# A two-layer trunk on eight cores: the own-token projections of layer 1 in plain float32 on 32-column tiles, and layer 1 laid out as 4 column quarters x 32 tokens

## The chip, the cores and the metric

One Trainium2 chip, eight cores, one launch. Each core computes its own 32 of the 256 tokens to the end; the first layer it computes for the 128 tokens that its own ones attend to (and keys and values for 128 more), so there is no exchange between cores. The metric is the device time in microseconds of the slowest of the eight cores. TensorE does the matrix products, VectorE (DVE) and ScalarE (ACT) the rest, GpSimd (POOL) issues gathers, SyncE (SP) issues weight loads.

## What is computed

```python
for layer in range(2):
    if layer == 0:   # differential attention: qkv [2048 x 6144], w_o [2048 x 2048]
        h = h + diff_attention(rms_norm(h, a_norm), a_w_qkv, ..., a_w_o, rel_bias)
    else:            # sliding window, 32 query heads of 64, 4 key heads, learned sinks
        h = h + sliding_window_attention(rms_norm(h, b_norm), k_sh, v_sh, b_w_q, ..., b_w_o, rel_bias)
    # PEER: q = x @ w_query [2048 x 2048]; 8 heads x 2 halves x 128 sub-keys; the best 16 x 16
    # pairs of a head give 16 experts: out = sum_k gate_k * gelu(u[e_k] . x) * v[e_k]
    h = h + peer(rms_norm(h, ffn_norm[layer]), peer_w_query[layer], sub_keys[layer], u[layer], v[layer])
    if layer == 0:
        k_sh, v_sh = shared_kv(h, kv_norm, kv_w, kv_k_norm)   # kv_w [2048 x 512]
```

Everything is float32. A token picks 8 x 16 = 128 experts per layer, and each one costs a row of `u` and a row of `v` of 2048 numbers (8 KB).

## The kernel before

**The ring.** All weights and expert rows pass through `raw`, eight slots of one unit; a unit is 128 partitions x 2048 float32 (1 MB). `RING_ORDER` fixes the order of all units: qkv, o0, pq0 (w_query of layer 0), experts 0, kv (4 units), bq (w_q of layer 1, 16), o1 (w_o, 16), pq1 (w_query of layer 1, 16), experts 1. Unit n goes to slot n % 8 and may be loaded when unit n - 8 is freed (`freed`, `wait_free`). SP issues the weight units (L1024), POOL the gathers of expert rows (L925), each in that order.

**A projection** (`project_act`, `project_dve`, `project_pe`) reads each weight unit in two pieces of 1024 columns. ACT copies a piece to float32r (`whi`, L311), DVE subtracts for the rest (`wlo`, L318, which frees the raw piece), and TensorE does three products of 512 columns (L373 to L375: hi x hi, hi x lo, lo x hi) per 128 rows of the contraction, accumulating a group of 512 output columns over 128 tokens. `whi` and `wlo` have three buffers (`SPLITS`). A unit is thus 2 pieces on ACT, 2 on DVE and 12 products. In the layer-1 projections bq, o1 and pq1 the 128 rows of the token tile are the core's own 32 tokens four times over (`pick` copies them, L419 and L1481).

**Attention of layer 1** is written into `bq_beside` and `o1_beside`: after each bq group of 512 columns come the norm of its query heads (`piece_square` to `piece_out`), the scores of one key head (L697), softmax, transposition (L735) and weighting (L755), and the operand of o1 (L770, L774).

**The second PEER** scores its sub-keys behind each of the four pq1 groups (`sub_turn_*`, `sub_scores_*`, L783 to L809). The 128 partitions are 4 copies of 32 tokens. Each copy takes half of the ranks of four heads, so a partition picks for 4 heads with 8 ranks each: 32 slots. The 19 steps up to the expert numbers of the first head (`select_step`, `IDX_STEPS`, L844 to L891) stand in `query_beside` between the pieces of pq1.

**Experts** (`experts_order`, `experts_pool`, `experts_dve`, `experts_act`, `experts_pe`): for each slot POOL gathers one row of u and one of v per partition (a unit each). DVE takes the product of the u rows with x (L944), four steps of selection for the next heads stand behind each slot, ACT takes gelu for four slots (L973) and makes a 128 x 128 matrix `diag` per slot (L967), in layer 1 from `copies`, which adds the four copies up. TensorE multiplies it with the v rows, four products of 512 columns (L990), into four banks. A u slot is freed by DVE, a v slot by TensorE. `experts_end` adds the result (L996), SP stores 32 rows (L1027).

Of the kernel before, what the change touches and what calls it, by code (L numbers as in the profile page):

```python
# [18 lines left out]
F32 = mybir.dt.float32  # L19
# [26 lines left out]
PH = 8  # L46
# [15 lines left out]
WEIGHTS = [("qkv", 3 * D // NB), ("o0", D // NB), ("pq0", D // NB), ("kv", 1), ("bq", D // NB), ("o1", D // NB), ("pq1", D // NB)]  # L62
# [12 lines left out]
def pieces_order(name):  # L75


    order = [(g, x) for g in range(GROUPS[name]) for x in range(PIECES)]
    if name == "o1":
        half = PIECES // 2  # L80
        order[:2 * PIECES] = [(g, first + x) for first in (0, half) for g in range(2) for x in range(half)]
    return order
# [14 lines left out]
RING_ORDER, PIECE0, GROUP0, GROUPS, RING_AT = [], {}, {}, dict(WEIGHTS), {}  # L97
_piece = _group = 0
for _name, _n in WEIGHTS:
    PIECE0[_name], GROUP0[_name] = _piece, _group  # L100
    if _name == "o0":
        for _q in range(KVH):
            RING_AT["bias", _q] = len(RING_ORDER)
            RING_ORDER.append(("bias", _q))
    for _i in range(_n * PIECES // 2):
        RING_AT[_name, _i] = len(RING_ORDER)
        RING_ORDER.append((_name, _i))
    _piece += _n * PIECES
    _group += _n
    if _name.startswith("pq"):  # L110
        _layer = int(_name[2])
        for _kind, _k in experts_order(SLOTS[_layer]):
            RING_AT[_kind + str(_layer), _k] = len(RING_ORDER)
            RING_ORDER.append((_kind + str(_layer), _k))
# [3 lines left out]
for _unit, (_name, _) in enumerate(RING_ORDER):  # L118
    _at = _unit % RING, "bias" if _name == "bias" else _name in PIECE0
# [14 lines left out]
PICKED = (PH, PH // 2)  # L134
RANKS = (TOPK, TOPK // 2)
SHARES = ([(slice(0, P), slice(0, TOPK))],
          [(slice(c * OWN, (c + 1) * OWN), slice(c % 2 * RANKS[1], (c % 2 + 1) * RANKS[1])) for c in range(COPIES)])
# [3 lines left out]
def build(nc, d):  # L141
    ctx = ExitStack()
    with ctx:
# [78 lines left out]
        with ExitStack() as c:  # L222
            peer0 = selection_buffers("_0", PICKED[0], SLOTS[0], c)
            h_own = sb("h_own", [P, D], c=c)
            g_own = sb("g_own", [P, D], c=c)
        with ExitStack() as c:
            with ExitStack() as c2:
# [3 lines left out]
                piece1 = sb("piece1", [P, 2, NB], c=c2)  # L231
                squares1 = sb("squares1", [P, NB], c=c2)
                qT1 = sb("qT1", [P, HEADS, OWN], c=c2)
# [30 lines left out]
        scored1, s1_min, p1_ready, p1_normed, p1_turned, pt1_ready, pv1_done, o1_hi, o1_lo = map(  # L264
# [1349 lines left out]
```

## Time and profile before

| | us |
|---|---|
| median of 3 runs | 1689.97 (1665.03 to 1691.85) |
| span of the profiled execution, slowest core (core 3) | 1678.3 |
| spans of the eight cores | 1651.8 to 1678.3 |
| last product of experts 0 ends | 1258.5 |
| last products of kv end | 1287 |
| first gather of experts 1 is issued | 1455.3 |
| last products of pq1 end | 1465 |
| last product of experts 1 ends | 1673.7 |

The profile gives the span of each core from its first to its last instruction; the median of the runs is 11.7 us above the slowest span, and what lies around a span is taken to be that much. All positions in time below are in us from the span's start on core 3.

### The profile page before, as it was taken

How to read it: one execution, taken by the hardware profiler on the slowest of the kernel's cores; microseconds unless marked ns; L12 is line 12 of the kernel's file. 1: busy time of each engine (PE TensorE's matmuls, PEld its weight loads, DVE VectorE, ACT ScalarE, POOL GpSimd, SP SyncE). 2: the span in 40 equal slices, each digit the busy share in tenths (PEclk: the TensorE clock that was granted, in tenths of full speed). 3: DMA queues.
4: the chain of work that ended last, by engine and by line, in shares of the span. 5: the costliest groups of instructions: out<-in, count | busy, mean ns of one | idle time of the engine just before them, and what ended most of it. 6: DMA issues, size and time to landing. Idle time of an engine off the chain costs nothing.

```text
span 1678.3 us, 11244 instructions; the slowest of 8 cores (1651.8 to 1678.3 us)
## 1 busy us (share of the span) xinstructions
PE 1231.2 (73%) x3784; PEld 715.0 (43%) x3784; DVE 937.5 (56%) x1455; ACT 480.4 (29%) x804; POOL 452.2 (27%) x378
## 2 busy tenths in 40 slices
PE   5999996899665766675676576576668879837677
PEld 3788885577422222232232232232226657612232
DVE  4955547798865665433333333333327778785532
ACT  4734442677412011100000000000016767521100
POOL 1000025000334433533433443443400000224441
PEclk9888897999878887977887888787899999957889
DMA  9984463289699999999999999999997869579997
GB/s 295 301 298 168 161 184 107 102 273 339 229 332 341 337 339 340 331 342 337 339 338 335 341 336 340 338 339 335 342 332 242 286 211 323 168 272 329 343 334 256
DMA packets 69096, 488.13 MB, mean 291 GB/s; under 512 B 8240, under 2 KB 8384, under 8 KB 10416
## 3 DMA queue, kind: packets, MB, share of 16 engines
q0 software_dynamic: 48976, 346.58, 61.2%
q1 hardware_dynamic: 20064, 140.85, 25.0%
q8 instruction: 30, 0.49, 0.1%
q14 instruction: 26, 0.21, 0.0%
HBM read 486.34 MB, written 1.05 MB: 290 GB/s over the span
## 4 chain that ended last, share of the span: by engine, by line
PE 37%; DMA 36%; DVE 11%; issue 9%; ACT 4%; POOL 2%; SPq 1%; another core or an unknown queue 1%; DVEq 0%; ACTq 0%
DMA raw<-in_u,idx 31%; PE ps L990 15%; PE ps L373 7%; PE ps L374 6%; PE ps L375 6%; DVE wlo L318 4%; DMA raw<-in_qkv 3%; POOL raw L925 2%; DMA raw<-in_v,idx 2%; ACT whi L311 2%; DVE raw L944 1%; ACT diag L967 1%; DVE s_sb L626 0%; PE ps L797 0%
## 5 line engine op out<-in xcount | busy, mean ns | idle before, releaser
L990 PE MATMUL ps<-raw,diag 128*128 128x512 f32 x1280 | 649.4, 668 | 359.4 <-ACT diag L967 339.6
L944 DVE CUSTOM_DVE_ANT_0 raw<-raw,xg 128x2048 f32<-128x2048 f32 x160 | 366.6, 2291 | 491.4 <-DMA raw<-in_u,idx 491.2
L990 PEld LDWEIGHTS ps<-raw,diag 128*128 128x128 f32 x1280 | 269.7, 216 | 737.9 <-issue 411.7
L318 DVE TENSOR_TENSOR wlo<-raw,whi 128x1024 fp32r<-128x1024 f32 x264 | 336.5, 1289 | 150.1 <-ACT whi L311 148.4
L925 POOL DMA_INDIRECT raw<-in_v,idx x160 | 223.3, 1396 | 513.2 <-PE ps L990 482.3
L311 ACT ACTIVATE whi<-raw 128x1024 fp32r<-128x1024 f32 x264 | 277.1, 1057 | 212.8 <-PE ps L375 203.4
L373 PE MATMUL ps<-whi,hT 128*128 128x512 f32 x656 | 281.0, 428 | 47.9 <-DVE wlo L318 44.7
L374 PE MATMUL ps<-wlo,hT 128*128 128x512 f32 x656 | 269.4, 411 | 0.0
L375 PE MATMUL ps<-whi,hT 128*128 128x512 f32 x656 | 269.1, 410 | 0.0
L925 POOL DMA_INDIRECT raw<-in_u,idx x160 | 184.0, 1150 | 296.5 <-DVE idx L891 238.8
L373 PEld LDWEIGHTS ps<-whi,hT 128*128 128x128 f32 x656 | 130.8, 199 | 99.3 <-DVE wlo L318 50.7
L375 PEld LDWEIGHTS ps<-whi,hT 128*128 128x128 f32 x656 | 130.8, 199 | 30.4
L374 PEld LDWEIGHTS ps<-wlo,hT 128*128 128x128 f32 x656 | 131.2, 200 | 25.7 <-issue 1.0
L967 ACT ACTIVATE diag<-ident,w 128x128 f32<-128x128 f32 x128 | 41.0, 390 | 347.7 <-DVE w L937 339.9
L973 ACT ACTIVATE ga<-ua,rstd 128x4 f32<-128x4 f32 x40 | 11.9, 297 | 405.3 <-DVE ua L944 405.3
L1052 POOL DMA_DIRECT2D raw<-bias_rows x32 | 16.7, 529 | 162.8 <-DVE wlo L318 162.8
L1057 POOL DMA_DIRECT2D g_row<-in_g_kv x1 | 0.6, 595 | 120.6 <-DVE xg L404 120.6
L417 PE MATMUL ps<-ident,xg 128*128 128x128 f32 x80 | 16.0, 339 | 21.2 <-DVE xg L404 20.2
L967 ACT ACTIVATE diag<-copies,w 128x128 f32<-128x128 f32 x32 | 10.3, 390 | 65.9 <-DVE w L937 62.5
L424 ACT ACTIVATE hT<-ps 128x512 fp32r<-128x512 f32 x28 | 16.5, 589 | 42.0 <-PE ps L417 42.0
L417 PEld LDWEIGHTS ps<-ident,xg 128*128 128x128 f32 x80 | 11.6, 172 | 26.4 <-issue 12.7
L429 DVE TENSOR_TENSOR hT<-ps,hT 128x512 fp32r<-128x512 f32 x28 | 19.1, 684 | 3.8 <-ACT hT L424 3.8
(177 smaller groups left out, 581.4 us busy)
## 6 DMA issues: line engine op xcount, KB each, us to landing
raw<-in_qkv SPq DMA_DIRECT2D x48, 1024.0 KB, 19.4
raw<-in_o SPq DMA_DIRECT2D x32, 1024.0 KB, 6.1
raw<-in_pq SPq DMA_DIRECT2D x32, 1024.0 KB, 8.0
raw<-in_bq SPq DMA_DIRECT2D x16, 1024.0 KB, 6.4
raw<-bias_rows POOLq DMA_DIRECT2D x32, 128.0 KB, 3.2
raw<-in_kv SPq DMA_DIRECT2D x4, 1024.0 KB, 13.9
raw<-in_u,idx POOLq DMA_INDIRECT x160, 12.9
raw<-in_v,idx POOLq DMA_INDIRECT x160, 16.8
```

What stands on the lines that cost most here:

```text
L311: nc.scalar.activation(whi[:, s % SPLITS, :], piece_raw(name, n), ACT.Copy).then_inc(hi_done, 1)
L318: nc.vector.tensor_tensor(wlo[:, s % SPLITS, :], piece_raw(name, n), whi[:, s % SPLITS, :].bitcast(F32), ALU.subtract).then_inc(lo_done, 1)
L373: nc.tensor.matmul(out, x_hi, w_hi, start=(k == 0), stop=False)
L374: nc.tensor.matmul(out, x_hi, w_lo, start=False, stop=False)
L375: last = nc.tensor.matmul(out, x_lo, w_hi, start=False, stop=(k == KC - 1))
L417: last = nc.tensor.transpose(turned_bank(c)[:, x, :], src[:, k * P:(k + 1) * P], ident[:, :])
L429: nc.vector.tensor_tensor(hT[:, 4 * c:4 * c + 4, 1, to], turned_bank(c), hT[:, 4 * c:4 * c + 4, 0, to].bitcast(F32), ALU.subtract).then_in ...
L925: g.indirect_dma_start(raw[:, unit % RING, :], None, d[kind + str(layer)], bass.IndirectOffsetOnAxis(ap=peers[layer]["idx"][:, k:k + 1], a ...
L944: nc.vector.tensor_tensor_reduce(out=rows, in0=rows, in1=xg[:, :], scale=1.0, scalar=0.0, op0=ALU.mult, op1=ALU.add, accum_out=b["ua"][:, ...
L967: nc.scalar.activation(b["diag"][:, x, :], spread[:, :], ACT.Copy, scale=b["w"][:, j * G + x:j * G + x + 1]).then_inc(diag_ready, 1)
L990: last = nc.tensor.matmul(ps[:, q, :], peers[layer]["diag"][:, k % G, :], raw[:, unit % RING, q * NB:(q + 1) * NB], start=(k == 0), stop=( ...
L1052: g.dma_start(bias(q)[s::SKEW], src).then_inc(bias_in[q], 16)
```

## The change

Everything up to the end of experts 0 is left as it was, but for four small loads of a row of gains (`g_last`) on POOL ahead of the first gathers. From there on:

- bq, o1 and pq1 are no longer split in hi and lo. A unit is now 128 rows of the weight with all 2048 columns (`as_rows`; for pq1 `as_halves`: two blocks of 128 rows with 4 x 256 columns). TensorE takes it from `raw` as it landed, in float32: four products with the 128 x 32 operand of the own tokens, one per quarter of the columns, each into its own 32 partitions of one bank (`own_unit_pe`, L802 of the new kernel). The last product frees the slot (`own_used`).
- Layer 1's residual `h_own`, norms, queries and end result are laid out as 4 column quarters x 32 tokens on the partitions. A quarter of w_query's columns is two heads, so a partition picks for 2 heads with all 16 ranks: again 32 slots.
- Attention runs after all of bq, in one go (`attend1`), with the o1 units of a key head (4) behind the operand of that head.
- pq1 is streamed in two halves: the first 8 units give head 0 of each partition, the second 8 head 1. Selection for head 0 stands between them on DVE.
- x for the u products is spread over the four copies by TensorE (`xs_spread_pe`), gains come from `g_last`.
- In experts 1 `diag` is 128 x 32, and the four products of a slot go to four groups of 32 partitions of one bank.

```diff
+OWN_WEIGHTS = ("bq", "o1", "pq1")
+OWN_UNITS = D * D // (P * UNIT)
...
         def freed(unit):
...
             if name in PIECE0:
                 return lo_done, PIECE0[name] + 2 * i + 2
+            if name in OWN0:
+                return own_used, OWN0[name] + i + 1
...
+        def own_unit_pe(pe, name, u, to, operand, k0, blocks, n):
+
+            unit = RING_AT[name, u]
+            wait_landed(pe, unit)
+            rows = raw[:, unit % RING, :].rearrange("p (k g n) -> p k g n", k=blocks, n=n)
+            for x in range(blocks):
+                for g in range(COPIES):
+                    last = nc.tensor.matmul(ps[quadrant(g), to, 0:n], operand(k0 + x), rows[:, x, g, :],
+                                            start=(k0 + x == 0), stop=(k0 + x == KC - 1))
+            last.then_inc(own_used, 1)
...
         def experts_pe(pe, layer):
...
                 for q in range(QUARTERS):
-                    last = nc.tensor.matmul(ps[:, q, :], peers[layer]["diag"][:, k % G, :], raw[:, unit % RING, q * NB:(q + 1) * NB],
+                    to, width = (ps[:, q, :], P) if layer == 0 else (ps[quadrant(q), V1_BANK, :], OWN)
+                    last = nc.tensor.matmul(to, peers[layer]["diag"][:, k % G, 0:width], raw[:, unit % RING, q * NB:(q + 1) * NB],
...
+            for q in range(QUARTERS):
+                g.dma_start(g_last[quadrant(q), :], quarter(d["g_ffn1"], q).to_broadcast([OWN, NB])).then_inc(g_last_in, 16)
             experts_pool(g, 0)
             g.wait_ge(psc_done, 4)
             g.dma_start(subk[:, :, :], d["subk"][1]).then_inc(subk_in, 16)
-            g.wait_ge(xg_ready, QUARTERS * S_BQ)
-            g.dma_start(g_row[:, :], d["g_ffn1"].to_broadcast([P, D])).then_inc(g_in, 16)
             experts_pool(g, 1)
...
+            mean1_dve(v)
+            inverse1_dve(v, link)
+            pq1_take_dve(v, 0)
+            for step in range(IDX_STEPS):
+                select_step(v, 1, 0, step, mark, marked)
+            pq1_take_dve(v, 1)
+            v.wait_ge(xg1_ready, QUARTERS)
             experts_dve(v, 1, mark, marked)
-            for q in range(QUARTERS):
-                experts_end(v, 1, q, h_own, slice(0, OWN))
+            own_end(v)
...
+            def bq_units():
+                for u in range(OWN_UNITS):
+                    if u % 4 == 0:
+                        pe.wait_ge(bq_op, u // 4 + 1)
+                    own_unit_pe(pe, "bq", u, BQ_BANK, lambda k: bqT[:, k, :], u, 1, NB)
+                    if u == OWN_UNITS - 3:
+                        piece_turn(pe, K1)
+
+            def o1_units(kvh):
+                pe.wait_ge(o1_op, kvh + 1)
+                for u in range(4 * kvh, 4 * kvh + 4):
+                    own_unit_pe(pe, "o1", u, O1_BANK, lambda k: o1T[:, k, :], u, 1, NB)
+
+            def attend1():
+                for kvh in range(KVH):
+                    scores1_pe(pe, kvh)
+                for kvh in range(KVH):
+                    turn1_pe(pe, kvh)
+                    weigh1_pe(pe, kvh)
+                    if kvh >= 1:
+                        o1_units(kvh - 1)
+                o1_units(KVH - 1)
+
+            def pq1_units(half):
+                for u in range(HALF_UNITS):
+                    own_unit_pe(pe, "pq1", half * HALF_UNITS + u, PQ1_BANKS[half], lambda k: pq1T[:, k % 4, k // 4, :], 2 * u, 2, HALF)
+                    if half == 0 and 2 <= u < 2 + COPIES:
+                        xs_spread_pe(pe, u - 2)
+                    if half == 0 and u == HALF_UNITS - 1:
+                        sum1_pe(pe)
+                    if half == 1 and u == 1:
+                        half_turn_pe(pe, 0)
+                    if half == 1 and u == 2:
+                        half_scores_pe(pe, 0)
...
-            project_pe(pe, "bq", own, quarters_turned(pe, S_BQ), bq_beside)
-            project_pe(pe, "o1", o1_tile, lambda c: pe.wait_ge(o1_lo, c + 1), o1_beside)
-            project_pe(pe, "pq1", next_tile, quarters_turned(pe, S_PQ1), query_beside(1, S_PQ1))
-            query_end(1)
+            own_pe(pe)
+            bq_units()
+            piece_turn(pe, Q1)
+            attend1()
+            xs_turn_pe(pe)
+            pe.wait_ge(pq1_op, 1)
+            pq1_units(0)
+            pq1_units(1)
+            half_turn_pe(pe, 1)
+            half_scores_pe(pe, 1)
             experts_pe(pe, 1)
```

TensorE's queue, before, in the bq group in which the first key head is weighted (L373 to L375 are the three products of a split piece, L735 the transposition of the probabilities, L755 the weighting, L697 the scores):

```order
L497 MATMUL ps<-ident,piece 128x32 x4
L735 MATMUL ps<-ident,s 128x128 x2
...
L373 MATMUL ps<-whi,hT 128x512
L374 MATMUL ps<-wlo,hT 128x512
L375 MATMUL ps<-whi,hT 128x512
L755 MATMUL ps<-pT,v 64x128 x2
...
L697 MATMUL ps<-kT,qT 128x128 x2
```

The same work now, from the own tokens' residual (L828) over bq and attention to the first two key heads' o1 units (L802 are the products of `own_unit_pe`, L522 and L524 the turned keys and queries, L727 the scores, L766 and L779 what L735 and L755 were):

```order
L828 MATMUL ps<-h,pick 32x512 x4
L802 MATMUL ps<-raw,bqT 32x512 x56
L522 MATMUL ps<-ident,k1d 128x128 x4
L802 MATMUL ps<-raw,bqT 32x512 x8
L524 MATMUL ps<-ident,piece 128x128 x4
L727 MATMUL ps<-kT,qT 128x128 x8
L766 MATMUL ps<-ident,s 128x128 x2
L779 MATMUL ps<-pT,v 64x128 x2
...
L802 MATMUL ps<-raw,o1T 32x512 x16
```

Attention has moved from between the bq and o1 pieces to a stretch of its own with no projection beside it on TensorE until the first operand of o1 is there.

DVE's queue, before, from the expert numbers of the first head to the first slots of experts 1 (L833 takes a group of pq1, L318 is a split, L944 the u product, L896 to L905 the gates):

```order
L891 SCALAR_TENSOR_TENSOR idx<-sel 32x8 x4
L318 TENSOR_TENSOR wlo<-raw,whi 128x1024
L833 TENSOR_SCALAR pqr<-ps,rstd 128x512
...
L833 TENSOR_SCALAR pqr<-ps,rstd 128x512
L944 ISA raw,ua<-raw,xg 128x2048
L944 ISA ua 128x1
```

And now, from the residual of attention (L1405) on (L851 spreads x, L877 takes a half of pq1, L945 to L991 are the selection, L1036 is the u product):

```order
L1405 TENSOR_TENSOR h_own<-h_own,ps 128x512
L1408 TENSOR_TENSOR xs<-h_own,g_last 128x512
L851 COPY xg<-ps 128x512 x4
L864 TENSOR_SCALAR means<-ps 128x1
L873 RECIPROCAL rstd<-means 128x1
L877 TENSOR_SCALAR pqr<-ps,rstd 128x256
L945 MAX st<-sc 128x8 x2
...
L991 SCALAR_TENSOR_TENSOR idx<-sel 128x16
L877 TENSOR_SCALAR pqr<-ps,rstd 128x256
L1036 ISA raw,ua<-raw,xg 128x2048
```

No split stands between the steps of the selection any more, and the expert numbers of head 0 come before DVE waits for the second half of pq1.

## Rows read from the trace of the kernel before

**Rows 1.** Spans and granted TensorE clock of the cores
```profile
core 3: 1678.3 us, clock 0.859
core 4: 1651.8 us, clock 0.877
```
**Rows 2.** Core 3 by stretch: PE, PEld, DVE, ACT, POOL busy (x), clock, DMA share, GB/s
```profile
1270.00:1288.00 18.00, 16.78 (x88) 13.29 (x86) 15.46 (x22) 10.82 (x15) 0.00 (x0) 1.00 0.72 238
1288.00:1318.00 30.00, 27.58 (x116) 20.38 (x116) 24.05 (x27) 22.32 (x28) 0.00 (x0) 1.00 0.80 263
1318.00:1345.00 27.00, 21.08 (x93) 14.80 (x92) 20.45 (x37) 21.86 (x35) 0.00 (x0) 1.00 0.77 255
1345.00:1384.00 39.00, 31.16 (x140) 21.90 (x139) 29.50 (x45) 26.53 (x42) 0.00 (x0) 0.96 0.64 221
1384.00:1436.00 52.00, 49.42 (x219) 38.35 (x218) 44.90 (x47) 39.45 (x49) 0.00 (x0) 1.00 0.98 324
...
1440.00:1456.00 16.00, 14.24 (x60) 9.85 (x60) 15.76 (x35) 9.21 (x11) 0.75 (x1) 1.00 0.00 1
1456.00:1480.00 24.00, 11.89 (x55) 9.34 (x54) 12.05 (x17) 8.61 (x12) 9.62 (x9) 0.78 0.89 288
1480.00:1500.00 20.00, 1.85 (x3) 0.84 (x4) 19.62 (x52) 4.02 (x8) 5.26 (x4) 0.50 0.80 284
1500.00:1525.00 25.00, 21.46 (x40) 9.12 (x39) 15.55 (x43) 1.81 (x6) 10.68 (x9) 0.79 0.80 259
1525.00:1650.00 125.00, 82.45 (x163) 34.44 (x162) 59.92 (x102) 13.33 (x31) 51.95 (x41) 0.81 0.99 339
1650.00:1668.00 18.00, 17.83 (x42) 7.46 (x41) 2.46 (x3) 1.69 (x5) 4.06 (x3) 1.00 0.90 315
```
**Rows 3.** Weight loads issued by SP, in order of time: start us, us over all of them
```profile
1384.35 48.55 SPq L1024 DMA_DIRECT2D raw<-in_pq  x16
```
**Rows 4.** DMA issues of the page: KB each, median us to landing
```profile
raw<-in_bq SPq DMA_DIRECT2D x16, 1024.0 KB, 6.4
```
**Rows 5.** PE in order of time: products side by side, and four of experts 0
```profile
332.93 0.64 PE L554 MATMUL ps<-raw,pick 128*32 128x256 f32 x8
...
1254.83 3.67 PE L990 MATMUL ps<-raw,diag 128*128 128x512 f32 x8 [2.13 <-DMA raw<-in_v,idx]
```
**Rows 6.** Groups of ACT from 1287 to 1470: busy us, mean ns, idle before
```profile
L718 ACT ACT_TABLE_LOAD x3 | 3.8, 1283 | 0.1
L719 ACT ACTIVATE s<-s,mx 128x128 f32<-128x128 f32 x8 | 3.1, 387 | 0.0
...
L718 ACT ACTIVATE es<-sink,mx 128x1 f32<-128x1 f32 x8 | 2.3, 287 | 0.6 <-DVE mx L711 0.6
...
L719 ACT ACTIVATION_READ_ACCUMULATOR s<-s,mx 128x1 f32 x8 | 1.5, 187 | 0.0
```
**Rows 7.** The chain of waits: norm of queries, selection, experts 1, the end
```profile
1348.84 0.67 DVE piece L1270
1349.54 0.63 ACT squares L453
...
1436.16 0.48 DVE st L844 x2
...
1526.79 14.78 DMA raw<-in_u,idx
...
1544.46 5.47 PE ps L990 x8
...
1551.39 14.62 DMA raw<-in_u,idx
...
1659.74 13.99 PE ps L990 x32
```
**Rows 8.** The first gather of experts 1 on POOL, in order of time
```profile
1455.25 1.84 POOL L925 DMA_INDIRECT raw<-in_u,idx  x1 [189.44 <-DVE idx L891]
```
**Rows 9.** The page's costliest groups: DVE's splits of weight pieces
```profile
L318 DVE TENSOR_TENSOR wlo<-raw,whi 128x1024 fp32r<-128x1024 f32 x264 | 336.5, 1289 | 150.1 <-ACT whi L311 148.4
```

More of the change, by code:

```diff
@@ L75, in pieces_order @@
 def pieces_order(name):
[L78 to L82, printed above, removed]
+    return [(g, x) for g in range(GROUPS[name]) for x in range(PIECES)]
 def last_piece(name, g):
@@ L131 @@
 STEPS_PER_PIECE = 2
[L134 to L137, printed above, removed]
+PICKED = (PH, PH // COPIES)
 FIRST_GROUP = 2
@@ new lines, in bq_operand_act, with own_pe, own_act @@
+        def bq_operand_act(a, c):
+            a.wait_ge(bq_turned, c + 1)
+            nc.scalar.copy(bqT[:, 4 * c:4 * c + 4, :].rearrange("p k t -> p (k t)"), ps[:, 4 + c, 0:4 * OWN]).then_inc(bq_op, 1)
+        def own_pe(pe):
+            pe.wait_ge(h_ready, QUARTERS)
+            for g in range(COPIES):
+                last = nc.tensor.matmul(ps[quadrant(g), OWN_BANK, :], pick[:, 0:OWN], quarter(h, g), start=True, stop=True)
+            last.then_inc(own_picked, 1)
+        def own_act(a):
+            a.wait_ge(own_picked, 1)
+            nc.scalar.copy(h_own[:, :], ps[:, OWN_BANK, :]).then_inc(own_ready, 1)
@@ new lines, in xs_turn_pe, with pq1_operand_act, xs_spread_pe @@
+        def xs_turn_pe(pe):
+            pe.wait_ge(xs_ready, 1)
+            for x in range(4):
+                last = nc.tensor.transpose(ps[:, XS_BANK, x * P:(x + 1) * P], xs[:, x * P:(x + 1) * P], ident[:, :])
+            last.then_inc(xs_turned, 1)
+        def pq1_operand_act(a):
+            a.wait_ge(xs_turned, 1)
+            nc.scalar.copy(pq1T[:, :, :, :].rearrange("p x g t -> p (x g t)"), ps[:, XS_BANK, :]).then_inc(pq1_op, 1)
+        def xs_spread_pe(pe, g):
+            last = nc.tensor.matmul(ps[:, SPREAD_BANKS[g], :], copies[quadrant(g), :], xs[quadrant(g), :], start=True, stop=True)
+            last.then_inc(xs_spread, 1)
@@ new lines, in half_turn_act, with half_scores_pe @@
+        def half_turn_act(a, half):
+            a.wait_ge(pq_turned, 4 + half + 1)
+            nc.scalar.copy(peer1["pqT"][:, half, 0:2, :].rearrange("p x t -> p (x t)"), ps[:, 4 + 2 * half, 0:HALF]).then_inc(pqT_ready, 1)
+        def half_scores_pe(pe, half):
+            pe.wait_ge(pqT_ready, 4 + half + 1)
+            pe.wait_ge(subk_in, 32)
+            for x in range(2):
+                last = nc.tensor.matmul(ps[:, 5 + 2 * half, x * P:(x + 1) * P], peer1["pqT"][:, half, x, :], subk[:, x, :],
+                                        start=True, stop=True)
+            last.then_inc(psc_done, 1)
@@ L903, in select_step @@
             else:
-                for part, ranks in SHARES[layer]:
-                    last = nc.vector.tensor_scalar(b["gates"][part, slots], b["gate"][part, head, ranks], b["ginv"][part, head:head + 1],
-                                                   None, ALU.mult)
-                mark(last)
+                mark(nc.vector.tensor_scalar(b["gates"][:, slots], gate, b["ginv"][:, head:head + 1], None, ALU.mult))
         def steps_behind(layer, slot):
@@ L1361, in _ @@
[L1361 to L1378 removed]
+                    bq_gain_dve(v, x - 3)
```

603 lines of the change are left out of this document (267 added, 336 removed).

## The prediction

> **What bounds the kernel now.** I read the spans of the cores first, then the table of stretches, the order of the issues, the chain of waits, and single rows of TensorE. The cores end within 27 us of each other, core 3 last at a granted clock of 0.859 [rows 1]; the sum below is for core 3. The change touches nothing before the end of experts 0 at 1258.5 that takes time there (four loads of 64 KB wait with POOL for the first expert numbers), so only the last 420 us count.
>
> In these the reader is to compare the columns of DMA share and GB/s [rows 2]. In the steady part of experts 1 (1525 to 1650) the 16 DMA engines are busy for 0.99 and move 339 GB/s: a unit of 1.049 MB costs 3.09 us, and nothing but fewer bytes could make that faster. In pq1 (1384 to 1436) the share is 0.98 at 324 GB/s, 3.24 us a unit; SP issues its 16 loads within 48.55 us, 3.21 us apart [rows 3]. So pq1 is already at what the DMA gives. The rest is not: bq and o1 run at 263, 255 and 221 GB/s, from 1440 to 1456 nothing moves at all, and the start of experts 1 gets 288, 284 and 259 GB/s [rows 2]. Where the DMA is not full, ACT, DVE and TensorE pass hi and lo pieces to each other (TensorE busy 27.58 of 30 us, DVE 24.05, ACT 22.32), with layer 1's attention written in between; in the hole of 16 us DVE is busy for 15.76 us, with the selection of the first head, for which the first gather waits until 1455.25 [rows 8]. The chain of waits confirms the steady part: a gather's 14.78 us, TensorE's 5.47, and the next gather 24.6 us after the first, which is 8 units of 3.07 us [rows 7].
>
> The change moves no fewer bytes: 48 units of own projections and 64 of experts, as before. What it can win is the holes.
>
> **The price of a unit on TensorE.** Before, a unit is 12 products and four splits. Now it is four float32 products of 512 columns (or eight of 256). One such product is two records in the trace; a slot of experts 0 with eight records takes 3.67 us at full clock, 5.47 us at the clock of 0.81 in experts 1 [rows 5, 7]. If the four products, each on its own 32 columns of the array, run side by side, a unit costs a quarter of that, 0.92 to 1.4 us. The trace holds this very form once: L554 of layer 0's attention multiplies with 128 x 32 operands into four groups of 32 partitions, 256 columns each, and its eight records end 0.64 us after the first starts [rows 5]. One after the other they would take half of 3.67, 1.8 us. They do run side by side. I take 0.9 us for a unit at full clock, and 1.8 where the clock is halved; 3.67 is the other bound, for the rival below. DMA brings one unit per 3.2 us, so TensorE is hidden at all but the last bound.
>
> With rows 2 on the clock: after 13 us with little on TensorE the granted clock is 0.50 (1.2 of 2.4 GHz) from 1480 to 1500. The Trainium skill ("TensorE: Matmul & The Clock Gate", Part 1) says the same as a rule: an array left idle falls to half its clock, and it speaks against this change, which leaves TensorE idle two thirds of the time. By that rule a unit costs 1.8 us rather than 0.9: still under 3.2, so the sum would grow only by 0.9 us where TensorE's last unit is exposed (the first of bq, the last of bq, of o1 and of experts 1), some 4 us. The measured range below holds it.
>
> **The terms, hole by hole.**
> - bq and o1, 1288 to 1384: 30 x 263 + 27 x 255 + 39 x 221 = 23.4 MB in 96 us [rows 2]. At 324 GB/s they take 72.2: **-23.8 us**.
> - 1440 to 1456, no traffic: head 0 is now selected between the halves of pq1, while eight units (25.7 us) of the second half arrive. Before, the selection lasts from 1436.16 to 1455.25 [rows 7, 8], 19.1 us, of which ten splits of 1.29 [rows 9] are 12.9; without them 6.2, and with the waits between its steps I take 8. The scores come after the third unit of the half, at 10 us; 10 + 2 + 8 = 20 is under 25.7. **-16 us**. If the selection takes the whole 19.1, 5 us come back.
> - start of experts 1, 1456 to 1525: 24 x 288 + 20 x 284 + 25 x 259 = 19.1 MB; at 339 they take 56.2 of 69: **-12.8 us**. DVE has now 2 heads to pick for rather than 4 and has the first one done, and the v slots are freed by a TensorE that is 4 times as fast. Bounds: 0 and -12.8; I take all of it, since a term below gives a part back.
> - 1650 to 1668 at 315 rather than 339 GB/s [rows 2]: **-1.3 us**.
> - The tail: the last row of v lands at about 1668, the last products end at 1673.7, because TensorE is four slots behind (32 records in 13.99 us [rows 7]). Four side by side take 0.9 to 1.8 us: **-4.3 us**. The end (residual, four stores) stays at 4.5 us.
> - kv, 1270 to 1287, is bound by TensorE (16.78 us busy of 18 [rows 2]); the four turns of the bq operand have a quarter of the columns: **-2 us**, bound 0.
>
> What comes back:
> - At the start of bq eight units have landed. The ninth load can go only when TensorE has used the first, and lands 6.4 us later [rows 4]; a stream has one each 3.2. **+3.2 us**, and up to 6.
> - Attention of layer 1 stands alone after bq. From the last bq unit come take, square, mean, root, scale, turn, copy, scores and the first minimum: nine steps of about 0.65 us, as the two in rows 7, and a table load of 1.28 [rows 6], 7.1 us. Then ACT's order asks for the exponentials of three key heads (2 x (0.287 + 0.387 + 0.187) = 1.72 us each and a load of 1.28 [rows 6]) and three copies of about 0.4 before the first o1 operand: 7.6. With some twenty hand-offs of 0.1 about 16.5 us. What hides it is the ring: eight o1 units take 25.7 us, and the ninth must be asked for 6.4 us before that runs out, at 19.3. **0 us**, with under 3 us to spare; bounds 0 and, for a chain of 30 us, +10.
> - Residual, turn and copy ahead of pq1 are 3.5 us, behind o1's last unit, hidden by the ring in the same way: 0.
> - The first u rows go by POOL one after another and DVE starts them behind the second half of pq1: **+3 us**, from 0 to the 12.8 of above.
>
> Sum: -23.8 - 16 - 12.8 - 1.3 - 4.3 - 2 + 3.2 + 3 = -54.0 us. Counted the other way round: the ninth bq unit lands at 1293.3, 39 further units of 3.21 bring pq1 to 1418.5, 64 of 3.09 the last v row to 1616.3, plus 3, 1.3 for the last slot and 4.5: 1625. The two agree within a microsecond. The span goes from 1678.3 to 1624; with the 11.7 us that lie around it, 1636, against the median of 1690 (ratio 0.968). About 2% (34 us) is what a measurement of this kernel can tell from no change, so this counts as faster.
>
> One rule would give more: the Trainium skill ("DMA: Bandwidth & Descriptors", opening table) puts the limit of the memory at about 358 GB/s per core, by which a unit is an estimated 2.93 us and the end some 20 us earlier. No stretch of rows 2 comes near it: 339 GB/s is at a share of 0.99, and the row decides.
>
> **Rivals.**
> - *The holes come back as other holes.* For: the attention chain has only 3 us to spare, and experts 1 lost 12.8 us at its start before, too, with DVE busy for 19.62 of 20 us. A chain of 30 us (+10), a selection that isn't covered (+5 to +16) and a start as slow as before (+10) give 1661 to 1672. Against: each of them is an engine's work counted above with a cover. Within 2%.
> - *Weights cannot be streamed at 324 GB/s in bq and o1.* If the loads there keep 263 GB/s, 3.99 us a unit, 40 units cost 31 us more: 1667. Against: pq1 gets 324 with the same loads [rows 2, 3].
> - *The column tiles don't overlap on long products, so TensorE is the bound: slower.* A unit costs 3.67 us at full clock, and 48 of them 176 us, from 1285 to 1461; with the attention alone on the path (16.5) and the turn ahead of pq1 (3.5) 1481, against 1465 before. That is 16 us more, and nothing of the start or tail is won: 1706; at the clock of experts 1, 5.47 us a unit, it would be 1792. It makes the kernel slower from 3.3 us a unit on, and by over 2% from 4.0. Against it stands L554 [rows 5].
>
> **How the numbers follow.** The forecast, 1636, has 0.79, with a range of its own of 1606 to 1656: below by 30 for no hole at all after kv (-6), weights at 3.09 us (-5), a full 19 us for the other cores, which end up to 27 us ahead of core 3 [rows 1], as the lowest of the three runs (1665) does; above by 20 for units at half the clock (+4), a chain that sticks out (+10) and 6 of the start. The holes that come back have 0.13, slow weights 0.04, the serial tiles 0.04, half of it above 1724. The range of 8 in 10 is 1604 to 1662. Faster by over 2% (below 1656): 0.80, the forecast's own share and a little of the first rival's. Within: 0.16. Slower: 0.04.
>
> **What would show it.** In the changed profile: the eight records of an own unit end about 1 us after the first starts; SP issues bq's last eight, o1's and pq1's loads about 3.2 us apart and without a pause of over 5 us; DMA share above 0.95 from 1293 on, also between 1410 and 1440; the first gather is issued before the last pq1 unit lands; the last gather lands near 1617 and the last products end within 2 us of it. The forecast is wrong if own units take over 3.2 us, if SP's issues pause during attention, if POOL waits for the expert numbers with the DMA empty, or if the steady part of experts 1 no longer runs at 339 GB/s.

## The result, and the profile after

| | before | after |
|---|---|---|
| median of 6 runs, us | 1688.72 (1665.03 to 1691.85) | 1609.16 (1604.31 to 1635.2) |
| ratio of undisturbed runs, 95% interval | | 0.9664 [0.9633, 0.9694] |

The kernel is 3.4% faster; the forecast was 1636 us and a ratio of 0.968. In some executions of either kernel the cores of one die run at a lower clock and the time is some 1.5% longer; the ratio leaves these out, which is why it is nearer to one than the quotient of the medians.

All readings below are for the stage behind experts 0: on each core the positions are counted from the end of experts 0's last product, and the median over the cores is taken (for the landings over those cores, four to eight, whose trace has all of them). (In the profiled execution of after cores 4 and 5 came 30 us late to that point. From there they are like the others.)

| us from the end of experts 0 | before | after | difference |
|---|---|---|---|
| ninth bq load issued | 25.1 | 26.4 | +1.3 |
| last bq unit landed | 59.7 | 55.4 | -4.3 |
| last pq1 unit landed | 181.1 | 152.9 | -28.2 |
| first u rows landed | 205.1 | 156.5 | -48.6 |
| last v rows landed | 402.6 | 350.6 | -52.0 |
| last product ended | 408.9 | 352.5 | -56.4 |
| end of the span | 413.5 | 356.7 | -56.8 |

So half of the gain lies ahead of the last pq1 unit, 20.4 us between it and the first u rows (24.0 before, 3.6 now), and the rest in the stream of experts 1 (3.4) and behind the last rows (4.8).

The table of stretches of after, core 0 (its experts 0 end at 1244.6), with the columns of [rows 2]:

```profile
1240.00:1277.00 37.00, 32.03 (x178) 19.71 (x178) 18.66 (x32) 13.25 (x26) 0.00 (x0) 0.91 0.64 227
1277.00:1302.00 25.00, 14.37 (x68) 2.30 (x68) 0.00 (x0) 0.59 (x1) 0.00 (x0) 0.59 1.00 323
1302.00:1318.00 16.00, 7.68 (x44) 4.06 (x44) 7.84 (x37) 8.40 (x31) 0.00 (x0) 0.61 1.00 343
1318.00:1350.00 32.00, 21.67 (x136) 4.07 (x128) 0.00 (x0) 1.35 (x5) 0.00 (x0) 0.71 1.00 350
1350.00:1399.00 49.00, 34.69 (x268) 12.30 (x268) 12.82 (x42) 3.44 (x7) 3.69 (x4) 0.64 0.99 338
1399.00:1425.00 26.00, 3.64 (x22) 1.61 (x14) 21.82 (x50) 5.11 (x7) 12.65 (x10) 0.50 0.99 328
1425.00:1550.00 125.00, 40.01 (x176) 5.84 (x176) 47.16 (x51) 8.61 (x31) 47.41 (x41) 0.53 0.99 342
1550.00:1590.00 40.00, 13.09 (x60) 1.70 (x56) 14.10 (x14) 2.62 (x10) 11.60 (x10) 0.54 0.99 336
1590.00:1602.00 12.00, 5.80 (x24) 0.69 (x24) 0.69 (x1) 0.00 (x0) 0.00 (x0) 0.50 0.45 173
```

The last but one column is the one to read. From 1277 to 1590 it is never under 0.99; in [rows 2] the same work has 0.80, 0.77, 0.64 and 0.00. TensorE works 40.01 of 125 us in experts 1 and its granted clock is 0.53 there; nobody waits for it. What is left is the first row, kv: 37 us at 227 GB/s, since the ring is full of loads that TensorE cannot yet use.

SP's loads in order of time, core 0 (start, us over all of them), answering to [rows 3]:

```profile
1226.58 50.59 SPq L1120 DMA_DIRECT2D raw<-in_bq  x16
1278.39 48.27 SPq L1120 DMA_DIRECT2D raw<-in_o  x16
1328.81 47.45 SPq L1120 DMA_DIRECT2D raw<-in_pq  x16
```

bq, o1 and pq1 now go at nearly one pace, 3.2 to 3.4 us a load (bq with the pause before its ninth). The ninth bq unit landed at 1277.14 and the last pq1 unit at 1398.75: 39 units in 121.6 us, 3.12 each. The rows of the own products and of the loads, from the page of the slowest core, 5 (busy us and mean ns; us to landing):

```profile
L802 PE MATMUL ps<-raw,bqT 128*32 128x512 f32 x128 | 21.7, 797 | 11.2 <-DMA raw<-in_bq 11.2
L802 PE MATMUL ps<-raw,o1T 128*32 128x512 f32 x128 | 22.6, 823 | 8.8 <-DMA raw<-in_o 8.8
...
raw<-in_bq SPq DMA_DIRECT2D x16, 1024.0 KB, 10.5
```

The chain of waits on core 0, from the last kv product to the end of the attention, and its last steps:

```profile
1276.85 23.59 DMA raw<-in_bq
1300.48 1.91 PE ps L802 x8
1302.41 0.76 DVE piece L1328
...
1313.65 0.38 ACT pT L771
1314.08 0.69 PE ps L779 x4
...
1316.54 4.89 PE ps L802 x32
...
1326.34 22.37 DMA raw<-in_o
1348.75 1.98 PE ps L802 x8
1350.74 23.14 DMA raw<-in_pq
...
1578.38 17.20 DMA raw<-in_v,idx
1595.72 1.97 PE ps L1085 x8
1597.71 0.69 DVE h_own L1095
```

Three things are to be seen. The stage is a chain of DMA pieces of 22 to 24 us (a load now waits behind seven others) with short pieces of TensorE between them. From the last bq product (1302.4) to the first o1 product (1316.5) the attention takes 14 us, and with the unit ahead of it 16; TensorE then works off four o1 units that lie ready, 32 records in 4.89 us. And the last slot of experts 1 ends 1.97 us after its rows land, where it was 13.99 us of four slots [rows 7].

POOL's first gather, core 0, answering to [rows 8]:

```profile
1394.39 0.97 POOL L1020 DMA_INDIRECT raw<-in_u,idx  x1 [181.09 <-DVE idx L991]
```

And the first and the last row of the selection on DVE, core 0, in order of time:

```profile
1385.88 0.49 DVE L945 MAX8 st<-sc 128x8 f32<-128x128 f32 x2 [8.35 <-ACT sc L900]
...
1393.94 0.18 DVE L991 SCALAR_TENSOR_TENSOR idx<-sel 128x16 uint32<-128x16 f32 x1
```

The selection takes 8.2 us and is through 4.6 us ahead of the last pq1 landing, so the gathers stand in the queue behind the last weights.

### The profile page after: what moved, and what is told of

The parts are those of the page before. It is cut to its first block, busy times and chain, and to the rows that moved or that the text cites. A ratio compares the mean times of both kernels' runs of the same rounds, so it can differ in the third digit from the quotient of the medians.

```text
span 1631.1 us, 10468 instructions; the slowest of 8 cores (1589.8 to 1631.1 us)
## 1 busy us (share of the span) xinstructions
PE 1149.5 (70%) x3670; PEld 618.1 (38%) x3670; DVE 786.7 (48%) x1226; ACT 355.9 (22%) x669; POOL 434.5 (27%) x381
## 4 chain that ended last, share of the span: by engine, by line
DMA 42%; PE 38%; issue 8%; DVE 6%; POOL 2%; ACT 2%; SPq 0%; POOLq 0%; DVEq 0%; ACTq 0%
DMA raw<-in_u,idx 33%; PE ps L1085 13%; PE ps L401 7%; PE ps L403 7%; PE ps L402 7%; DMA raw<-in_v,idx 3%; DMA raw<-in_pq 3%; POOL raw L1020 2%; DVE wlo L346 2%; DMA raw<-in_qkv 2%; DMA raw<-in_bq 2%; DVE raw L1036 1%; PE ps L802 1%; ACT diag L1060 1%; PE ps L572 1%
## 5 line engine op out<-in xcount | busy, mean ns | idle before, releaser
L1085 PE MATMUL ps<-raw,diag 128*128 128x512 f32 (+1 forms) x1280 | 613.7, 769 | 385.8 <-ACT diag L1060 325.1
L1036 DVE CUSTOM_DVE_ANT_0 raw<-raw,xg 128x2048 f32<-128x2048 f32 x160 | 366.7, 2292 | 510.9 <-DMA raw<-in_u,idx 510.9
L1085 PEld LDWEIGHTS ps<-raw,diag 128*128 128x128 f32 (+1 forms) x1280 | 237.6, 212 | 760.2 <-issue 409.5
L346 DVE TENSOR_TENSOR wlo<-raw,whi 128x1024 fp32r<-128x1024 f32 x168 | 221.6, 1326 | 137.7 <-ACT whi L339 135.5
L401 PE MATMUL ps<-whi,hT 128*128 128x512 f32 x464 | 208.9, 450 | 21.5 <-DVE wlo L346 19.9
L339 ACT ACTIVATE whi<-raw 128x1024 fp32r<-128x1024 f32 x168 | 177.1, 1057 | 187.2 <-PE ps L403 179.4
L402 PE MATMUL ps<-wlo,hT 128*128 128x512 f32 x464 | 203.2, 438 | 0.0
L403 PE MATMUL ps<-whi,hT 128*128 128x512 f32 x464 | 203.1, 438 | 0.0
L401 PEld LDWEIGHTS ps<-whi,hT 128*128 128x128 f32 x464 | 102.7, 221 | 49.9 <-DVE wlo L346 21.9
L403 PEld LDWEIGHTS ps<-whi,hT 128*128 128x128 f32 x464 | 102.5, 221 | 21.2
L402 PEld LDWEIGHTS ps<-wlo,hT 128*128 128x128 f32 x464 | 103.0, 222 | 18.6
L802 PE MATMUL ps<-raw,pq1T 128*32 128x256 f32 x256 | 26.5, 563 | 12.0 <-DMA raw<-in_pq 11.2
L802 PE MATMUL ps<-raw,bqT 128*32 128x512 f32 x128 | 21.7, 797 | 11.2 <-DMA raw<-in_bq 11.2
L802 PE MATMUL ps<-raw,o1T 128*32 128x512 f32 x128 | 22.6, 823 | 8.8 <-DMA raw<-in_o 8.8
```

Source lines behind the costliest of these rows:

```text
L339: nc.scalar.activation(whi[:, s % SPLITS, :], piece_raw(name, n), ACT.Copy).then_inc(hi_done, 1)
L346: nc.vector.tensor_tensor(wlo[:, s % SPLITS, :], piece_raw(name, n), whi[:, s % SPLITS, :].bitcast(F32), ALU.subtract).then_inc(lo_done, 1)
L401: nc.tensor.matmul(out, x_hi, w_hi, start=(k == 0), stop=False)
L402: nc.tensor.matmul(out, x_hi, w_lo, start=False, stop=False)
L403: last = nc.tensor.matmul(out, x_lo, w_hi, start=False, stop=(k == KC - 1))
L802: last = nc.tensor.matmul(ps[quadrant(g), to, 0:n], operand(k0 + x), rows[:, x, g, :], start=(k0 + x == 0), stop=(k0 + x == KC - 1))
```

## The experiments

Every experiment is read in the same table, us from the end of experts 0, median over the cores:

| | last pq1 landed | first u issued | last v landed | last product | end |
|---|---|---|---|---|---|
| before | 181.1 | 196.8 | 402.6 | 408.9 | 413.5 |
| after | 152.9 | 149.6 | 350.6 | 352.5 | 356.7 |
| e9_before_no_attention | 156.4 | 169.2 | 373.2 | 380.3 | 384.8 |
| e2_before_narrow_v | 182.6 | 198.2 | 401.6 | 403.6 | 408.6 |
| e3_wide_own | 195.8 | 210.1 | 411.6 | 413.6 | 417.9 |
| e4_own_twice | 155.0 | 151.0 | 352.0 | 353.9 | 358.1 |
| e5_no_attention | 154.8 | 150.8 | 352.9 | 354.7 | 359.0 |
| e6_attention_longer | 163.2 | 159.1 | 361.6 | 363.5 | 367.7 |
| e7_late_selection | 153.6 | 166.4 | 368.3 | 370.1 | 374.3 |
| e1_wide_v | 152.9 | 149.8 | 351.4 | 357.7 | 364.0 |

Three kernels that should agree with after up to the last pq1 landing (e1, e4, e7) stand at 152.9, 155.0 and 153.6, so a difference under about 2 us says nothing. The ratios are to the kernel before, run beside the experiment. After itself (0.9664) did not run beside them, and the ratios take in what lies ahead of the stage too, so what an edit costs is read from this table, which takes in only the stage that the edits touch. Where a ratio and the stage differ by more (e1, e4, e9), the rest is not explained here.

**The attention taken out of before (e9).** The kernel before, with its own splits and its 12 products a unit, but without layer 1's attention between them (the own rows and the residuals stay):

```diff
-                if g >= 1 and x == 4:
-                    piece_square(a, Q1 + g - 1, GROUP0["bq"] + g)
...
-                if g >= 2 and x == 6:
-                    probs1_act(a, g - 2)
...
-            project_pe(pe, "o1", o1_tile, lambda c: pe.wait_ge(o1_lo, c + 1), o1_beside)
+            project_pe(pe, "o1", o1_tile, quarters_turned(pe, S_KV), o1_beside)
```

> The kernel before, with layer 1's attention left out (no norms of q and k pieces, no scores, minima, exponentials, turns or weighing; the o1 products read the operand of the kv projection instead), so that in bq and o1 only the splits, the 12 products of a unit, the own rows of h and the residuals are left. The output therefore lacks layer 1's attention. Question: did bq and o1 run at 221 to 263 GB/s before because of the attention written between the splits, or because of the splits and the 12 products themselves? Theory A (the attention between them): pq1, with the same splits and products, ran at 324 GB/s, so bq and o1 should now run near it. The last pq1 load then lands about 160 us after the end of experts 0 rather than 181, and everything behind it is earlier by the same 15 to 24 us. Rival B (splits and products are the bound by themselves, and pq1 was quick for another reason): the last pq1 load lands at 175 to 181, 0 to 6 us earlier than before. Selection and experts 1 are as before in both.

Measured: the last pq1 unit lands at 156.4, 24.7 us earlier than before, and the stage ends 28.7 earlier. The ratio, 0.9884 [0.9818, 0.995], says faster by less and doesn't settle whether by 2%. The stretches of its core 3:

```profile
1240.00:1280.00 40.00, 34.35 (x153) 26.23 (x152) 31.38 (x41) 24.82 (x35) 0.56 (x1) 0.91 0.76 267
1280.00:1330.00 50.00, 49.93 (x209) 38.12 (x208) 42.62 (x39) 37.06 (x36) 0.00 (x0) 1.00 0.99 323
1330.00:1375.00 45.00, 42.68 (x186) 32.88 (x186) 40.61 (x41) 33.92 (x41) 0.00 (x0) 1.00 1.00 343
```

Theory A holds and rival B falls: with splits and 12 products bq and o1 run at 323 and 343 GB/s. But TensorE is busy for 49.93 of 50 us there and DVE for 42.62: the pipeline keeps up only as long as nothing else is asked of it. So 24.7 us of the time ahead of the last pq1 landing, where the change won 28.2, were the attention's. SP's loads of o1 and pq1 on the same core:

```profile
1293.82 43.20 SPq L1024 DMA_DIRECT2D raw<-in_o  x16
1340.38 47.61 SPq L1024 DMA_DIRECT2D raw<-in_pq  x16
```

That is a load every 2.86 and every 3.15 us, and most land 9 to 11 us after their issue, so about three are in the queue. The first gather still comes 12.8 us after that landing; this hole is another one (e7).

**Own products without column tiles (e3).** The same loads, the same number of products, each with a 128-column operand, so that the four of a block can't run beside each other (the operand is a stand-in, and the values are left out):

```diff
-                    last = nc.tensor.matmul(ps[quadrant(g), to, 0:n], operand(k0 + x), rows[:, x, g, :],
-                                            start=(k0 + x == 0), stop=(k0 + x == KC - 1))
+                    last = nc.tensor.matmul(ps[:, to, 0:n], copies[:, :], rows[:, x, g, :],
+                                            start=(k0 + x == 0 and g == 0), stop=(k0 + x == KC - 1 and g == COPIES - 1))
```

> The changed kernel with the column tiles of bq, o1 and pq1 taken away: each of the four products of a unit has a 128 x 128 operand (copies, a stand-in) and writes all 128 partitions, so they cannot run side by side; the projections' values are left out. Theory: a unit costs 3.7 us at full clock, 0.55 above what the DMA needs (3.12), and the first eight, already landed, 2.7 more each: 40 x 0.55 + 8 x 2.7 = +44, between +30 and +60 us over 1609 (1640 to 1670). Rival (time follows TensorE's work): 48 x 2.8 = +132, 1741.

Measured: ratio 1.0056 [1.0021, 1.0091], 0.6% slower than before, which is within the 2% that count as the same; the stage ends 61.2 us later than after's, just above the 30 to 60 expected. Core 0 by stretch:

```profile
1300.00:1350.00 50.00, 41.72 (x116) 19.56 (x115) 7.83 (x37) 8.98 (x32) 0.00 (x0) 0.85 0.64 230
1350.00:1400.00 50.00, 49.08 (x121) 21.61 (x120) 0.00 (x0) 1.35 (x5) 0.00 (x0) 0.98 0.76 259
1400.00:1440.00 40.00, 37.82 (x137) 25.81 (x136) 4.14 (x6) 2.49 (x4) 0.00 (x0) 0.96 0.71 246
```

SP's loads on core 0:

```profile
1230.90 74.26 SPq L1120 DMA_DIRECT2D raw<-in_bq  x16
1308.27 70.56 SPq L1120 DMA_DIRECT2D raw<-in_o  x16
1383.25 61.77 SPq L1120 DMA_DIRECT2D raw<-in_pq  x16
```

TensorE is busy for 49.08 of 50 us with the DMA at 0.76, and a load goes every 4.7 us in o1 and 4.1 in pq1 (15 steps each). The last pq1 unit lands 42.9 us later than in after, and since TensorE is behind, the scores and the first gather come later still: the expectation had counted neither that nor the attention, which a late TensorE no longer has covered (15 steps of 3.67 us would be 55 of the 70.56 us in o1; the attention's chain is some 14 of the rest). So the column tiles carry the change: the whole gain and a little more goes with them. This kernel is the prediction's third rival, the one with serial tiles, and 0.6% slower than before. The rival had 1% (1706), and more than 2% from 4.0 us a unit on. It counted the tail as lost with the rest, but in e3 the last product still ends 2.0 us after the last rows, as in after.

**Own products made twice (e4).** Every product of an own unit is issued a second time into the same bank:

```diff
-                for g in range(COPIES):
+                for turn, g in enumerate([*range(COPIES), *range(COPIES)]):
...
-                                            start=(k0 + x == 0), stop=(k0 + x == KC - 1))
+                                            start=(k0 + x == 0 and turn < COPIES), stop=(k0 + x == KC - 1 and turn >= COPIES))
```

> The changed kernel with every product of bq, o1 and pq1 made twice into the same sums (the projections come out doubled). Theory: a unit costs TensorE 1.8 us at full clock or 3.9 at half; with more work the granted clock should stay high, so it remains under 3.12 and only the first eight bq units and the last unit of each stage show: 0 to +10 us over 1609. Rival (time follows TensorE's work): 48 x 0.9 to 1.9 = +43 to +91.

Measured: ratio 0.9732 [0.9681, 0.9783]; the stage ends 1.4 us later than after's, no more than the scatter. Two stretches of core 0:

```profile
1277.00:1302.00 25.00, 23.03 (x216) 6.71 (x208) 0.00 (x0) 0.59 (x1) 0.00 (x0) 1.00 1.00 354
...
1318.00:1350.00 32.00, 28.16 (x252) 7.90 (x248) 0.11 (x1) 1.35 (x5) 0.00 (x0) 0.99 0.99 345
```

Twice the work on TensorE is free here: the clock granted goes from 0.59 and 0.71 to 1.00 and 0.99, and the DMA stays full. The ratio is 0.0068 above after's, more than 1.4 us explain; the two intervals overlap.

**Layer 1's attention left out of after (e5).** All calls of the attention and of the norms of q and k beside the own projections are removed, and o1 multiplies with the bq operand:

```diff
...
-            piece_turn(pe, Q1)
-            attend1()
+            for u in range(OWN_UNITS):
+                own_unit_pe(pe, "o1", u, O1_BANK, lambda k: bqT[:, k, :], u, 1, NB)
```

> The changed kernel without the attention of layer 1 and without the norms of its queries and keys: o1 multiplies with the operand of bq and starts as soon as its units have landed. Theory (the eight slots of the ring cover the 17 us chain): the DMA has no hole there in the changed kernel (o1 units land 3 us apart throughout), so 0, within 3 us of 1609. Rival (the chain that stands alone costs time): -8 to -17 us.

Measured: ratio 0.9686 [0.9645, 0.9726]; the last pq1 unit lands at 154.8 and the stage ends 2.3 us later than after's, that is, nothing is won. In before the same removal won 24.7 us. This pair is the core of the case: written between the splits of a pipeline that had no time to spare, the attention cost 24.7 us, and as one block, in the new layout and with TensorE free, it costs none. How much of that is the place, how much the free TensorE and how much the smaller number of steps in the new layout, the pair does not tell: no run has the attention written between the own units of the new kernel.

**The attention made longer (e6).** Twenty copies on ACT, one after the other, ahead of its exponentials:

```diff
             def attend1_act():
+                for n in range(20):
+                    if n > 0:
+                        a.wait_ge(late, n)
+                    nc.scalar.copy(squares1[:, :], junk[:, :]).then_inc(late, 1)
```

> The changed kernel with 20 copies of 128 x 512 on ACT, one after another, between the queries and the first exponential (some 12.5 us; the sum is unchanged). In the changed kernel the ninth o1 load is issued at 1318.47 on core 0 and could have gone as late as about 1320 to 1322 without a hole. Theory: the ring covers the first 2 to 4 us, the rest is paid one for one: +8 to +11 us over 1609. Rival (the chain is paid in full from its first us): +12.5. Rival (hidden altogether): 0.

Measured: ratio 0.9707 [0.969, 0.9723]; the last pq1 unit lands 10.3 us later and the stage ends 11.0 later. Two stretches of core 0:

```profile
1300.00:1330.00 30.00, 11.92 (x56) 3.96 (x56) 3.75 (x15) 14.29 (x24) 0.00 (x0) 0.50 1.00 348
1330.00:1350.00 20.00, 13.65 (x100) 4.20 (x104) 4.08 (x22) 8.31 (x34) 0.00 (x0) 0.76 0.51 168
```

The ring goes on loading for a while (348 GB/s) and then runs out of free places: 20 us at half the share. The edit was meant to add 12.5 us. From the last bq product to the first o1 product it is 25.4 us now and 14.1 in after, on every core, so the chain grew by 11.2. Of these 10.3 or 11.0 are paid, and 0.2 to 0.9 were covered, less than the scatter of 2 us. The attention just fits under its cover (e5), with next to nothing to spare.

**The scores of the first half asked for late (e7).** The edit moves the turn and the scores of half 0 behind the last pq1 unit:

```diff
-                    if half == 1 and u == 1:
-                        half_turn_pe(pe, 0)
-                    if half == 1 and u == 2:
-                        half_scores_pe(pe, 0)
...
-            half_turn_pe(pe, 1)
-            half_scores_pe(pe, 1)
+            for half in range(2):
+                half_turn_pe(pe, half)
+                half_scores_pe(pe, half)
```

> The changed kernel without the streaming in halves: the turn and the scores of the first half stand behind the last pq1 unit on TensorE, so the selection of head 0 starts when all of pq1 is done. In the changed kernel the first gather is issued at 1394.4 on core 0 and the last pq1 unit lands at 1398.8. Theory: the first gather is then issued some 3.5 + 8.3 us behind the last pq1 product, at about 1413, 19 us later, of which some 4 to 5 were to spare: +13 to +17 us over 1609. Rival (experts 1 catches up, since DVE and TensorE are idle there): 0 to +4.

Measured: ratio 0.9756 [0.9735, 0.9777]; the first gather is issued 16.8 us later and the stage ends 17.6 us later, slightly more than the 13 to 17 expected. The hole is back, on core 0:

```profile
1395.00:1415.00 20.00, 7.91 (x55) 3.26 (x56) 8.26 (x34) 0.75 (x2) 0.44 (x1) 0.50 0.23 81
```

The selection (DVE busy 8.26 us) is now alone on the path. This is what the halves are worth: 17.6 of the 56.8 us.

**The experts' products wide again, in after (e1), and narrow, in before (e2).**

```diff
-            spread = (ident[:, :], copies[:, 0:OWN])[layer]
-            width = (P, OWN)[layer]
+            spread = (ident[:, :], copies[:, :])[layer]
+            width = P
...
-                    to, width = (ps[:, q, :], P) if layer == 0 else (ps[quadrant(q), V1_BANK, :], OWN)
+                    to, width = ps[:, q, :], P
...
```

> The changed kernel with experts 1 as before: diag 128 x 128 from copies, four products of 512 columns into four banks, the rest unchanged. Theory (the DMA bounds everything from the ninth bq unit on): a slot costs TensorE 3.7 to 5.4 us instead of 2, still under the 6.2 us that its two rows take to land, so only the tail grows, where TensorE falls some slots behind: +4 to +10 us over the changed kernel's 1609. Rival (the gain is TensorE's work in experts 1): 32 slots x 3.4 us, up to +56, back towards 1665.

And in the kernel before:

```diff
...
-                    last = nc.tensor.matmul(ps[:, q, :], peers[layer]["diag"][:, k % G, :], raw[:, unit % RING, q * NB:(q + 1) * NB],
+                    to, width = (ps[:, q, :], P) if layer == 0 else (ps[q * OWN:(q + 1) * OWN, 0, :], OWN)
+                    last = nc.tensor.matmul(to, peers[layer]["diag"][:, k % G, 0:width], raw[:, unit % RING, q * NB:(q + 1) * NB],
...
```

> The kernel before with one part of the change alone: in experts 1 diag is 128 x 32 and the four products go to four groups of 32 partitions of one bank. Theory: wins the tail (4 us) and a part of the slow start of experts 1: -4 to -10 us against before (ratio 0.994 to 0.997). Rival (this is where the gain sits): ratio 0.966.

Measured: ratio of e1 0.9811 [0.9732, 0.9889], of e2 0.9978 [0.9926, 1.0031], the second no different from before. In both pairs the last v rows land at the same time (+0.8 and -1.0). What differs is the way from there to the last product: 6.3 us wide in both kernels, 1.9 and 2.0 narrow. The end of e1 on core 0, in its chain of waits:

```profile
1570.01 30.18 PE ps L1085 x64
```

Eight slots in a row, 3.77 us each, where after has a slot of 1.97 and waits for rows. The wide form also costs 2.1 us more behind it (four additions instead of one), so the stage ends 7.3 us later than after's in e1, and 4.9 earlier than before's in e2. By the ratios e1 stands 1.5% above after, some 24 us: what is over the 7.3 does not lie in the stage, and its cause stays open.

## Why the prediction was right, and where it was not

The mechanism held: no byte less, and the holes in the stream gone. The forecast put the stage at -54.0 us, and it moved by -56.8; that the two are so near is partly luck, as the terms show. Point by point:

- *The price of an own unit on TensorE.* Foreseen 0.9 us at full clock and 1.8 at half; the sum and the first sign took 0.9. Measured for the eight records of a bq or o1 unit at the halved clock 1.91 and 1.98. That they run side by side was read off L554 [rows 5]; e3 shows what the other reading would have cost.
- *bq and o1.* Foreseen -23.8 -2 (kv) +3.2 (the late ninth load) = -22.6; measured -28.2. The late load and kv together were to cost 1.2 and cost 1.3. **The step that missed is the price of a unit in the stream**: 3.21 us was read from pq1 of before, where it was an issue distance at share 0.98 and 324 GB/s, and taken for what the DMA gives. But there SP issued its loads 3.21 us apart on all eight cores, each behind a slot that DVE had just freed, with TensorE busy for 49.42 of 52 us [rows 2]: more likely the pace of the split pipeline. Now it is 3.12, and 39 units of it differ by 3.5 us. The ninth unit also landed 32.5 us after experts 0 (core 0) and not the 34.8 of the forecast. "pq1 is already at what the DMA gives" was thus a few per cent wrong. That the holes were those of the attention between the splits was only said in passing; e9 shows it.
- *The attention alone.* Foreseen a chain of 16.5 us, hidden, with under 3 us to spare. Measured 16 from the last bq landing to the first o1 product, 0 cost (e5), and less than the scatter of 2 us left to spare (e6).
- *The hole of the selection.* Foreseen: selection in 8 us, in the shadow of the second half, -16, and then +3 for a start of the gathers behind the last unit. The selection took 8.2, and the gather was issued 4.4 us ahead of that landing. **The +3 was wrong**: with the expert numbers known early nothing is left to wait for, and the gap between the landings is 3.6 us, an ordinary step. The gap shrank by 20.4 us, against 13 foreseen. Another part is a matter of where a microsecond was counted: the hole was taken to end at 1456, but the first u rows land 6.5 us and more behind their issue. On core 3 of before the DMA moved 145 GB/s from 1456 to 1460 and 313 to 1464, some 2.6 us lost against 339, which the forecast had in the next term.
- *The start of experts 1.* **Foreseen -12.8 and -1.3, of which some 2.6 belong to the gap, measured -3.4** for the whole stream from the first u rows to the last v rows (197.5 before, 194.1 after). The rest of the term was mis-sized because it was read on core 3 alone. There the last v rows landed 408.9 us after experts 0, 6.3 later than on the median core. On core 0 of before the first 51 us lost 4.9 us against 341 GB/s (26 us at 311 and 25 at 306, below), where core 3 lost 12.8 in 69. The prediction had bounded the term by 0 and -12.8, and took the end that was further off.
- *The tail.* Foreseen -4.3 behind the last rows; measured 6.3 to 1.9, -4.4, shown twice (e1, e2).

The stretches of core 0 of before on which the fifth point rests:

```profile
1444.00:1470.00 26.00, 11.32 (x58) 8.61 (x57) 19.94 (x40) 8.71 (x13) 14.09 (x11) 0.77 0.90 311
1470.00:1495.00 25.00, 13.88 (x28) 6.11 (x29) 20.98 (x55) 4.44 (x9) 9.15 (x7) 0.69 0.91 306
1495.00:1640.00 145.00, 100.55 (x199) 41.95 (x198) 69.38 (x121) 16.19 (x40) 57.73 (x47) 0.82 1.00 341
```

Errors of both signs, then: the own stage and the gap came out 5.6 and 7.4 us better than foreseen, the stream of experts 1 worse by 10.7. This is why the sum looks better than its terms: about 11 us of one sign and 13 of the other cancelled, and nothing in the forecast said that they would.

The absolute time was 27 us too high (1609 against 1636, near the low end of the range), and most of that is no term at all. **The base was wrong by two steps.** The 11.7 us "around" a span were the difference between a median of three runs and the span of another execution. In the six runs of after the time is 1.8 to 2.7 us above the slowest span of the same run, so 9.5 us were added for nothing. And core 3 reached the end of experts 0 at 1258.5 in that execution; a span of 1607 with a stage of 356.7 puts it at 1250, 8.2 us earlier. The rest, 8.8 us, is that the stage takes 356.7 us and not 365.5; 6.3 of these, again, are core 3's, whose stage was that much longer before than the median core's. The ratio was spared, since both errors of the base stood in the time before as well.

The first rival, holes that come back, is refuted by the share of 0.99 and 1.00 from 1277 to 1590. Weights that cannot be streamed at 324 GB/s: refuted by the same column. The serial tiles are refuted for the change and shown to be what they were taken for by e3.

Of the two rules of the Trainium skill that the prediction weighed: the array left idle did fall to the lower level, 0.50 to 0.53 (1.2 of 2.4 GHz) through experts 1 (by "TensorE: Matmul & The Clock Gate", Part 1, the trace agrees). It costs at most the second microsecond of the last slot, and e4 shows that TensorE's time has no price while it keeps up with a full DMA (e3 shows where it no longer does). The 358 GB/s of the Trainium skill's "DMA: Bandwidth & Descriptors", opening table, was set aside since no stretch came near it. Now 16 us of 343, 32 us of 350 and, in e4, 25 us of 354 come within 1 to 4% of it, so it is no longer far from every row. Over all 39 units, though, 1.049 MB in 3.12 us are 336 GB/s, and the gathers of experts 1 run at 342: for the sum the rows of before (324 and 339) were the nearer guide.

What stays open in part: why a weight unit costs 3.12 us now and 3.21 before. Eight loads are in the queue rather than about two, but it does not take eight: e9 has about three and moves 343 GB/s over 45 us, with the splits of before. That leaves the pace of the split pipeline as the likely cause of the 3.21; no run changed the queue or the pace alone. Not tried: bq streamed ahead of kv, to use the 37 us at 227 GB/s around kv. At 343 GB/s its bytes would take 24.5 us, so up to 12.5 us lie there, if the ring can hide kv's TensorE time.

## What to carry to other kernels

When a stream of weights shares engines with other work, ask what covers it. As one block it is free up to what the ring buffers, here some 17 us of eight units. Between units whose engines have no time to spare it is paid, 24.7 us here; between units with time to spare it was not tried. If the next transfer depends on a selection, cut the stream so that the selection has its input before the last piece arrives. In a forecast, read each term on more than one core, and take what lies around a span from runs that list both.

## What the runs showed of the hardware that was not expected

- Four float32 products on 32-column tiles side by side take a quarter of the time of four on 128 columns, also for 512 columns each. A unit of 1 MB costs TensorE 1.91 to 1.98 us at a granted clock of 0.5. With the same products twice (e4) the granted clock rises to 1.00, and 216 records take 23.03 us, 0.85 us for eight, against 3.67 for the eight of a 128-column slot [rows 5].
- More work for TensorE came at no cost while the DMA was full, and the granted clock rose with it: from 1318 to 1350 e4 has 252 records for 136 of after's, in 28.16 busy us for 21.67, at 0.99 for 0.71.
- With eight 1 MB loads in the queue the DMA reached 343 to 350 GB/s at share 1.00 (354 over 25 us of e4), and a load then lands after 22 to 24 us; with about three (e9) it reached 343 and they land after 9 to 11; before it had 324 at 0.98 with about two, the loads of pq1 landing after 6.7 to 7.2. A share of 1.00 is not one rate: while its queue filled, from 1277 to 1302, after had 323 GB/s.
